# A hybrid decoder layer on eight cores: parameters in the first transfer, 64x64 gate products, attention reordered, residual and last gain by TensorE

## The chip, the cores and the metric

The kernel runs as one program on the 8 cores of one Trainium2 chip (two dies, cores 0 to 3 and 4 to 7). Nothing is exchanged between cores. The metric is the device time of the slowest core in microseconds (us). Engines are named as in the profile: PE (TensorE; PEld its weight loads), DVE (VectorE), ACT (ScalarE), POOL (GpSimd), SP (SyncE, which here only issues transfers).

## The reference

One decoder layer on 512 rows of width 1024. A recurrent branch (RG-LRU) and a dilated attention read the same normalised input; their outputs are normalised, projected, and added to the input; an MLP and a last norm follow. All of it is float32.

```python
u = rms_norm(h, norm1_g); z = u @ w_in
q, k, v, xl, gl = split(z)
attn = dilated_attention(rope(q), rope(k), v)
lru = gelu(gl) * rg_lru(causal_conv(xl))     # 8 gate blocks of 64x64 for r, 8 for i
h = h + concat(rms_norm(attn, g_a), rms_norm(lru, g_l)) @ w_out
u = rms_norm(h, norm2_g)
h = h + square(relu(u @ w_mlp_up)) @ w_mlp_down
out = rms_norm(h, final_g)
```

## The kernel before, in words

Each core owns 64 of the 512 rows and computes all 1024 columns for them. Keys, values and the recurrence need earlier rows too, so each core works on a window of 512 rows for the recurrence and 384 for the keys and values. All weights pass through every core: about 52 MB. Products of the input side (keys, recurrent input, values) are done as three fast passes on split operands (high times high, high times low, low times high, each 128x512); products of the core's own rows (query and gate input, w_out, both MLP matrices) take the raw float32 weights, as two 64-column halves side by side (`two_halves`, L374 to L379).

Every engine has one hand-written list of instructions, kept apart by semaphores; an engine runs its list strictly in order, so the order in which the functions are called is the schedule.

SP (L225 to L291) issues the parameters (28 KB, L259), then eight blocks of the start stream (each 512 KB: 128 input channels for 512 rows, and the key weights of the same channels, L227), then weights in units of 1 MB into 18 slots, each reused when its reader is done. `xo` (L282) is the residual input, `final_gain` (L284) the last norm's gain, broadcast to 64 rows.

PE (its list is L611 to L656) goes through: 12 warming products; `keys` by eight blocks of channels; `lru_input` for the four blocks of 128 recurrent channels; `own_input`; then, mixed, `gates(c)` (two 128x128 by 512 products in float32, weights with zeros off the two 64x64 blocks), `turn_keys` and `turn_own` (transposes), `scores(p)` for four pairs of heads in two banks of PSUM, `values_of`, `turn_probs`, `lru_sum`, `weighted_values`, `output`; then the MLP as eight groups of eight products, `up` and `down`, and last `add_halves` for the last norm's sum of squares.

What hangs on what around the change: `gates(c)` waits for DVE's `conv(c)` and for ACT's tanh of the gates before (L477). DVE's list (from L998) has, in this order, the evacuation of the turned keys and of the turned query (`evacuate_own`, L921), the gate arithmetic of blocks 0 and 1, a split of V's weights, `recurrence(0)`, `score_max` of pairs 0 and 1 (L973), `recurrence(1)`, `conv(2)` (L937). `scores(2)` waits for `score_max(0)`, as it takes its bank. ACT evacuates the turned probabilities (L745) and V's three tiles (L706). `weighted_values(0)` waits for all three tiles of V (L522). In the last stretch DVE adds the residual to the down product (`y`, L1096), ACT squares and sums, PE adds the two halves, DVE makes the mean, POOL its power, and DVE and ACT scale half of the columns each (L1103, L834).

## Time and profile before

| | us |
|---|---|
| median of 3 runs (lowest, highest) | 181.02 (180.92, 182.25) |
| the profiled execution | 181.56 |
| its span on the slowest core (core 3) | 179.5 |
| spans of the eight cores | 170.1 to 179.5 |

| engine of core 3 | busy us | share of the span |
|---|---|---|
| PE | 168.1 | 94% |
| PEld | 91.2 | 51% |
| DVE | 68.2 | 38% |
| ACT | 63.8 | 36% |
| POOL | 16.1 | 9% |

A span runs from a core's first instruction to its last; the execution's time also holds what lies around it (2.0 us here). The profile's transfers moved 52.17 MB at a mean of 291 GB/s. An engine's busy share is a mean over stages with different limits, so the stages are read one by one, on the slowest core and on others of the eight.

### The profile page before, as it was taken

The page shows a single profiled execution, that of the slowest core. Times are in us where ns is not written, and L with a number is a line of the kernel's source. Part 1 is how long each engine was busy: PE and PEld are TensorE (multiplying, and loading weights), DVE is VectorE, ACT ScalarE, POOL GpSimd, SP SyncE. Part 2 cuts the span into 40 slices and gives each one's busy share as a digit, 9 for nine tenths or more (in the row PEclk, how much of TensorE's full clock was granted, in tenths as well). Part 3 has the DMA queues.
Part 4 walks back from the last instruction along what each step waited for, and adds up shares of the span by engine and source line. Part 5 has one row for each costly group of instructions (what it writes and reads, how often), then busy time and mean ns, then how long its engine had stood idle before and what let it go on. Part 6 is the DMA issues. An engine that isn't in the chain of part 4 may idle for free.

```text
span 179.5 us, 1865 instructions; the slowest of 8 cores (170.1 to 179.5 us)
## 1 busy us (share of the span) xinstructions
PE 168.1 (94%) x706; PEld 91.2 (51%) x706; DVE 68.2 (38%) x131; ACT 63.8 (36%) x101; POOL 16.1 (9%) x44
## 2 busy tenths in 40 slices
PE   7799999999689999999999799999999999999960
PEld 7688878743448776688774233333333333233210
DVE  0399695566788897955401600000000000000030
ACT  3697664123969854886321101110011001110011
POOL 2000004800210000031501010000000000000001
PEclk9999999999979999999999998888888888888886
DMA  5999999999999999608999999999999999997002
GB/s 104 311 313 319 322 345 360 329 326 343 345 345 347 343 340 350 217 4 239 290 312 267 370 365 329 336 343 356 340 343 369 334 345 338 356 330 241 0 0 58
DMA packets 8823, 52.17 MB, mean 291 GB/s; under 512 B 1136, under 2 KB 1520, under 8 KB 3312
## 3 DMA queue, kind: packets, MB, share of 16 engines
q1 hardware_dynamic: 8736, 51.94, 86.9%
q10 hardware_dynamic: 80, 0.13, 0.2%
q8 instruction: 5, 0.08, 0.2%
q14 instruction: 2, 0.02, 0.1%
HBM read 51.81 MB, written 0.26 MB: 290 GB/s over the span
## 4 chain that ended last, share of the span: by engine, by line
issue 39%; DMA 24%; PE 22%; SPq 5%; DVE 3%; ACT 3%; POOL 1%; POOLq 0%; DVEq 0%; ACTq 0%
DMA raw<-w_stream_dram 16%; DMA xo<-x_own_dram 8%; SPq L227 2%; PE ps L392 2%; PE ps L389 2%; PE ps L395 2%; PE ps L371 2%; PE ps L373 2%; PE ps L372 2%; ACT split L678 2%; PE ps L378 2%; PE ps L485 2%; SPq L230 2%; PE ps L484 2%; PE ps L509 1%
## 5 line engine op out<-in xcount | busy, mean ns | idle before, releaser
L378 PE MATMUL ps<-raw,f 128*64 128x512 f32 x64 | 34.4, 700 | 0.0
L379 PE MATMUL ps<-raw,f 128*64 128x512 f32 x64 | 34.4, 700 | 0.0
L379 PE MATMUL ps<-raw,u 128*64 128x512 f32 x64 | 34.3, 689 | 0.0
L378 PE MATMUL ps<-raw,u 128*64 128x512 f32 x64 | 34.3, 689 | 0.0
L1096 DVE TENSOR_TENSOR y<-ps,h 128x512 f32<-128x512 f32 x1 | 0.7, 692 | 66.4 <-PE ps L379 66.4
L378 PEld LDWEIGHTS ps<-raw,f 128*64 128x64 f32 x64 | 10.0, 157 | 22.6 <-issue 22.6
L378 PEld LDWEIGHTS ps<-raw,u 128*64 128x64 f32 x64 | 9.4, 153 | 19.8 <-issue 19.6
L389 PE MATMUL ps<-split,u_hi 128*128 128x512 f32 x48 | 14.6, 412 | 1.1 <-ACT split L685 1.1
L371 PE MATMUL ps<-u_hi,split 128*128 128x512 f32 x32 | 14.5, 452 | 0.0
L824 ACT ACTIVATE f<-ps 128x512 f32<-128x512 f32 x4 | 2.4, 598 | 33.5 <-PE ps L570 33.5
L395 PE MATMUL ps<-split,u_lo 128*128 128x512 f32 x48 | 13.5, 390 | 0.0
L373 PE MATMUL ps<-u_hi,split 128*128 128x512 f32 x32 | 12.8, 399 | 0.0
L372 PE MATMUL ps<-u_lo,split 128*128 128x512 f32 x32 | 12.7, 396 | 0.0
L389 PEld LDWEIGHTS ps<-split,u_hi 128*128 128x128 f32 x48 | 8.8, 188 | 3.8 <-ACT u_hi L682 1.3
L855 DVE TENSOR_TENSOR split<-raw,split 128x2048 fp32r<-128x2048 f32 (+1 forms) x5 | 9.2, 1861 | 3.2 <-ACT split L678 3.2
L937 DVE SCALAR_TENSOR_TENSOR hidden<-conv_in,params,hidden 128x512 f32<-128x512 f32 x12 | 9.0, 751 | 2.9 <-ACT hidden L714 2.7
L395 PEld LDWEIGHTS ps<-split,u_lo 128*128 128x128 f32 x48 | 9.0, 188 | 2.0
L379 PEld LDWEIGHTS ps<-raw,f 128*64 128x64 f32 x64 | 10.0, 157 | 0.0
L308 POOL TENSOR_TENSOR rstd<-mean_sq,minus_half 128x1 f32<-128x1 f32 x4 | 2.2, 549 | 85.3 <-DVE mean_sq L996 85.3
L819 ACT ACTIVATE z_rows<-ps,rstd 128x512 f32<-128x512 f32 x4 | 2.8, 689 | 19.2 <-PE ps L379 19.2
L379 PEld LDWEIGHTS ps<-raw,u 128*64 128x64 f32 x64 | 9.4, 153 | 0.0
L678 ACT ACTIVATE split<-raw 128x2048 fp32r<-128x2048 f32 (+1 forms) x5 | 7.7, 1563 | 4.0 <-DMA raw<-w_stream_dram 4.0
(144 smaller groups left out, 257.5 us busy)
## 6 DMA issues: line engine op xcount, KB each, us to landing
raw<-w_stream_dram SPq DMA_DIRECT2D x43, 1024.0 KB, 23.3
xk<-start_stream_dram SPq DMA_DIRECT2D x8, 512.0 KB, 9.4
raw<-w_stream_dram SPq DMA_DIRECT2D x2, 512.0 KB, 30.0
gate_w<-gate_w_dram SPq DMA_DIRECT2D x1, 512.0 KB, 26.2
xo<-x_own_dram SPq DMA_DIRECT2D x1, 256.0 KB, 14.5
final_gain<-final_g_dram SPq DMA_DIRECT2D x2, 128.0 KB, 14.1
bias<-bias_table_dram SPq DMA_DIRECT2D x1, 196.0 KB, 23.4
consts<-eye_sel_dram SPq DMA_DIRECT2D x1, 128.0 KB, 14.9
```

The lines of the kernel that those rows point to most:

```text
L227: sp.dma_start(xk[:, kb, :, :], start_stream[kb].rearrange("p (e s) -> p e s", e=2)).then_inc(start_in[kb], 16)
L230: sp.dma_start(raw[raw_slot(n)][:, :], w_stream[n]).then_inc(raw_in[raw_slot(n)], 16)
L371: pe.matmul(dst, a_hi, b_hi, start=first, stop=False)
L372: pe.matmul(dst, a_hi, b_lo, start=False, stop=False)
L373: return pe.matmul(dst, a_lo, b_hi, start=False, stop=last)
L378: pe.matmul(dst[0:OWN, :], act, weights[:, first_col:first_col + COLS], start=first, stop=last)
L379: return pe.matmul(dst[OWN:P, :], act, weights[:, first_col + COLS:first_col + 2 * COLS], start=first, stop=last)
L389: pe.matmul(bank(banks_of[kt]), u_hi[:, kb, (kt + 1) * P:(kt + 2) * P], hi, start=first, stop=False)
L395: last = pe.matmul(bank(banks_of[kt]), u_lo[:, kb, (kt + 1) * P:(kt + 2) * P], hi, start=False, stop=last_block)
L678: act.activation(hi[:, cols], raw[raw_slot(n)][:, cols], ACT.Copy).then_inc(hi_done, 1)
L855: dve.tensor_tensor(lo[:, cols], raw[raw_slot(n)][:, cols], hi[:, cols].bitcast(f32), ALU.subtract).then_inc(lo_done, 1)
L937: ins = dve.scalar_tensor_tensor(hidden[:, c % 2, :], conv_in[:, c % 2, j:j + SEQ], params[:, j * CB + c:j * CB + c + 1], hidden[:, c % 2, ...
```

## The change

Six parts. (1) The parameters no longer have a transfer of their own: their 56 columns stand ahead of block 0 in its transfer. One of the 12 warming products goes. (2) The gate weights are kept as 64x64 blocks (256 KB in place of 512 KB) and a gate block is four products of 64x64 by 512, two for each of the two banks. (3) `gates(1)` comes ahead of `turn_own`; all four `scores` follow `lru_input(2)`, in four banks, and DVE does its four maxima together. (4) One block of V's first half comes ahead of `gates(2)`; V's second half is done tile by tile, ACT evacuates each tile when it is done, both remaining turns of probabilities follow it, and `weighted_values` comes ahead of `lru_sum` and of the first half of `output`. (5) The residual enters the down product's bank as a product of the identity with `h`. (6) The last gain arrives as one row of 4 KB and is spread by two products with ones; squares and the gain's multiplication read PSUM; ACT makes the last mean.

```diff
             def load_start(kb):
-                sp.dma_start(xk[:, kb, :, :], start_stream[kb].rearrange("p (e s) -> p e s", e=2)).then_inc(start_in[kb], 16)
+                if kb == 0:
+                    sp.dma_start(start_x[:, 0:PARAMS + 2 * SEQ], start_lead).then_inc(start_in[kb], 16)
+                else:
+                    sp.dma_start(xk[:, kb, :, :], start_stream[kb - 1].rearrange("p (e s) -> p e s", e=2)).then_inc(start_in[kb], 16)
...
-            sp.dma_start(params[:, :], params_in).then_inc(params_sem, 16)
...
-            for hf in range(2):
-                sp.dma_start(final_gain[hf * OWN:(hf + 1) * OWN, :], final_g[:, hf * COLS:(hf + 1) * COLS].to_broadcast([OWN, COLS]))\
-                  .then_inc(final_gain_in, 16)
+            sp.dma_start(gain_row[0:1, :], final_g).then_inc(final_gain_in, 16)
...
+            def values_by_block(kb):
+                if kb == 0:
                     pe.wait_ge(k_evac, KEY_TILES)
                     pe.wait_ge(xl_evac, 3)
+                    pe.wait_ge(max_done, PAIRS)
...
+            def values_by_tile(kt):
...
+                for kb in range(KB // 2, KB):
...
+                    last = three_passes(bank(V_BANKS[kt]), u_hi[:, kb, at], u_lo[:, kb, at], hi[:, cols], lo[:, cols], False, kb == KB - 1)
+                last.then_inc(v_summed, 1)
...
-                pe.matmul(bank(GATE_BANKS[0]), gate_w[:, 0, c, :], hidden[:, c % 2, :], start=True, stop=True)
-                pe.matmul(bank(GATE_BANKS[1]), gate_w[:, 1, c, :], hidden[:, c % 2, :], start=True, stop=True).then_inc(gates_done, 1)
+                for g in range(2):
+                    for e in range(2):
+                        part = slice(e * HEAD_DIM, (e + 1) * HEAD_DIM)
+                        last = pe.matmul(bank(GATE_BANKS[g])[part, :], gate_w[part, g, c, :], hidden[part, c % 2, :], start=True, stop=True)
+                last.then_inc(gates_done, 1)
...
-                if p >= 2:
-                    pe.wait_ge(max_done, p - 1)
-                pe.matmul(bank(SCORE_BANKS[p % 2], KEYS), q_bd[:, p, :], kT[:, p, :], start=True, stop=True).then_inc(scores_done, 1)
+                pe.matmul(bank(SCORE_BANKS[p], KEYS), q_bd[:, p, :], kT[:, p, :], start=True, stop=True).then_inc(scores_done, 1)
...
+            def residual():
+                pe.matmul(bank(DOWN), ident, h[:, :], start=True, stop=False)
+            def spread_gain():
+                pe.wait_ge(final_gain_in, 16)
+                for hf in range(2):
+                    last = pe.matmul(bank(GAIN_SPREAD)[hf * OWN:(hf + 1) * OWN, :], ones[0:1, 0:OWN], gain_row[0:1, hf * COLS:(hf + 1) * COLS],
+                                     start=True, stop=True)
+                last.then_inc(gain_spread, 1)
             def down(p, g):
+                if p == 0:
+                    residual()
+                if p == 1:
+                    spread_gain()
                 pe.wait_ge(f_ready, p + 1)
...
-            keep_warm(2, 12)
+            keep_warm(2, 11)
...
             gate_tanh(2)
             decays(2)
-            exponentials(2)
-            exponentials(3)
+            evacuate_probs(0)
+            evacuate_probs(1)
             gate_tanh(3)
             decays(3)
-            evacuate_probs(0)
-            evacuate_probs(1)
             root(2)
             root(3)
+            evacuate_values(0)
+            evacuate_values(1)
             evacuate_probs(2)
+            evacuate_values(2)
             evacuate_probs(3)
-            for kt in range(KEY_TILES):
-                evacuate_values(kt)
...
-            act.wait_ge(y_ready, 1)
-            act.activation(squares[:, :], y[:, :], ACT.Square, accum_out=sum_sq[:, FIN:FIN + 1]).then_inc(y_squared, 1)
+            act.wait_ge(mlp_used, UNITS - UNIT_MLP)
+            act.activation(squares[:, :], bank(DOWN), ACT.Square, accum_out=sum_sq[:, FIN:FIN + 1]).then_inc(y_squared, 1)
+            act.wait_ge(eps_ready, 1)
+            act.wait_ge(y_summed, 1)
+            act.activation(mean_sq[:, FIN:FIN + 1], bank(HALF_SUM, 1), ACT.Identity, bias=eps[:, :], scale=1.0 / D_MODEL).then_inc(y_mean, 1)
...
-            score_max(0)
-            score_max(1)
+            for p in range(PAIRS):
+                score_max(p)
             recurrence(1)
             gate_output(1)
             conv(2)
...
-            dve.wait_ge(mlp_used, UNITS - UNIT_MLP)
-            dve.tensor_tensor(y[:, :], bank(DOWN), h[:, :], ALU.add).then_inc(y_ready, 1)
-            dve.wait_ge(final_gain_in, 32)
-            dve.wait_ge(y_ready, 1)
-            dve.tensor_tensor(y_out[:, :], y[:, :], final_gain[:, :], ALU.mult).then_inc(y_gained, 1)
-            mean_square(HALF_SUM, FIN, D_MODEL, y_summed, y_mean)
+            dve.wait_ge(gain_spread, 1)
+            dve.tensor_copy(final_gain[:, :], bank(GAIN_SPREAD)).then_inc(gain_ready, 1)
+            dve.wait_ge(y_squared, 1)
+            dve.wait_ge(gain_ready, 1)
+            dve.tensor_tensor(y_out[:, :], bank(DOWN), final_gain[:, :], ALU.mult).then_inc(y_gained, 1)
```

PE's list around the turned keys and query, before (`u_own` is the own rows' input, `k_rows` and `qg_rows` the keys and the query with the gate input, `hidden` the convolution's output):

```order
L379 MATMUL ps<-raw,u_own 64x512
L484 MATMUL ps<-hidden,gate_w 128x512
L485 MATMUL ps<-hidden,gate_w 128x512
L490 MATMUL ps<-consts,k_rows 128x128 x12
L498 MATMUL ps<-consts,qg_rows 128x128 x4
L484 MATMUL ps<-hidden,gate_w 128x512
L485 MATMUL ps<-hidden,gate_w 128x512
L371 MATMUL ps<-u_hi,split 128x512
```

The same place on PE after the change:

```order
L386 MATMUL ps<-raw,u_own 64x512
L503 MATMUL ps<-hidden,gate_w 64x512 x4
L509 MATMUL ps<-consts,k_rows 128x128 x12
L503 MATMUL ps<-hidden,gate_w 64x512 x4
L517 MATMUL ps<-consts,qg_rows 128x128 x4
L378 MATMUL ps<-u_hi,split 128x512
```

The second gate block has moved from behind the turned query to ahead of it. Next, PE's list around the third gate block before (`kT` and `q_bd` make the scores, `split` with `u_hi` and `u_lo` in sweeps of three is a block of V):

```order
L373 MATMUL ps<-u_hi,split 128x512
L509 MATMUL ps<-kT,q_bd 128x384 x2
L484 MATMUL ps<-hidden,gate_w 128x512
L485 MATMUL ps<-hidden,gate_w 128x512
L389 MATMUL ps<-split,u_hi 128x512 x3
```

and after:

```order
L380 MATMUL ps<-u_hi,split 128x512
L396 MATMUL ps<-split,u_hi 128x512 x3
L399 MATMUL ps<-split,u_hi 128x512 x3
L402 MATMUL ps<-split,u_lo 128x512 x3
L503 MATMUL ps<-hidden,gate_w 64x512 x4
L396 MATMUL ps<-split,u_hi 128x512 x3
```

The last two scores have gone from here to earlier, and one block of V stands ahead of the gates. Last, PE's list at the end of V before (`lru_sq` is the recurrent branch's sum, `mix` the output projection, `prob_t` with `values` the weighted values):

```order
L395 MATMUL ps<-split,u_lo 128x512 x3
L534 MATMUL ps<-ones,lru_sq 128x1
L378 MATMUL ps<-raw,mix 64x512
L379 MATMUL ps<-raw,mix 64x512
L378 MATMUL ps<-raw,mix 64x512
L379 MATMUL ps<-raw,mix 64x512
L527 MATMUL ps<-prob_t,values 128x128 x12
```

and after:

```order
L380 MATMUL ps<-split,u_lo 128x512
L535 MATMUL ps<-consts,prob 128x128 x6
L544 MATMUL ps<-prob_t,values 128x128 x12
L551 MATMUL ps<-ones,lru_sq 128x1
L385 MATMUL ps<-raw,mix 64x512
```

Between V's last product and the weighted values there were the sum and two blocks of the output projection; now there are the six transposes of probabilities of pairs 2 and 3.

## Rows read from the trace of the kernel before

**Rows 1.** Cores: span and mean granted TensorE clock of three cores.

```profile
core 0: 170.1 us, clock 0.993
...
core 3: 179.5 us, clock 0.911
...
core 7: 178.9 us, clock 0.909
```

**Rows 2.** Windows of core 3: stretch, length, each engine's busy us, PEclk, DMA share, GB/s.

```profile
110.00:120.00 10.00, 10.00 (x42) 3.33 (x40) 0.00 (x0) 1.29 (x2) 0.00 (x0) 0.81 1.01 345
...
160.00:170.00 10.00, 10.00 (x39) 3.14 (x40) 0.00 (x0) 0.60 (x1) 0.00 (x0) 0.81 0.49 163
```

**Rows 3.** Timeline of core 3, the end: start, us, engine, line, op, [idle before <-releaser].

```profile
172.94 0.69 DVE L1096 TENSOR_TENSOR y<-ps,h 128x512 f32<-128x512 f32 x1 [66.38 <-PE ps L379]
173.67 0.63 ACT L831 ACTIVATE squares<-y 128x512 f32<-128x512 f32 x1 [12.90 <-DVE y L1096]
```

**Rows 4.** Timeline of SP on core 7, its first transfers.

```profile
0.74 0.38 SPq L259 DMA_DIRECT2D params<-params_dram  x1
1.18 4.91 SPq L227 DMA_DIRECT2D xk<-start_stream_dram  x8
```

**Rows 5.** Timeline of ACT on core 7, its first work on block 0.

```profile
7.21 0.72 ACT L682 ACTIVATE u_hi<-xk,params 128x512 fp32r<-128x512 f32 x1 [4.98 <-DMA xk<-start_stream_dram]
```

**Rows 6.** Timeline of ACT on core 3, the same instruction.

```profile
6.17 0.72 ACT L682 ACTIVATE u_hi<-xk,params 128x512 fp32r<-128x512 f32 x1 [3.93 <-DMA xk<-start_stream_dram]
```

**Rows 7.** Timeline of PE on core 7, the first product of the keys.

```profile
8.60 1.52 PE L389 MATMUL ps<-split,u_hi 128*128 128x512 f32 x3 [2.62 <-ACT split L685]
```

**Rows 8.** Windows of core 7 at the start, columns as in rows 2.

```profile
3.00:4.00 1.00, 1.00 (x7) 1.00 (x6) 0.00 (x0) 0.00 (x0) 0.00 (x0) 1.00 0.00 0
...
9.00:11.00 2.00, 2.00 (x6) 1.55 (x5) 1.65 (x4) 1.75 (x3) 0.00 (x0) 0.50 0.95 317
```

**Rows 9.** Timeline of PE on core 7: turned keys, turned query, gate blocks 1 to 3.

```profile
48.82 1.47 PE L490 MATMUL ps<-consts,k_rows 128*128 128x128 f32 x12
50.16 0.66 PE L498 MATMUL ps<-consts,qg_rows 128*128 128x128 f32 x4
50.66 1.02 PE L484 MATMUL ps<-hidden,gate_w 128*128 128x512 f32 x2
51.52 1.02 PE L485 MATMUL ps<-hidden,gate_w 128*128 128x512 f32 x2
...
66.72 1.12 PE L484 MATMUL ps<-hidden,gate_w 128*128 128x512 f32 x2 [0.65 <-DVE hidden L937]
...
72.74 1.13 PE L484 MATMUL ps<-hidden,gate_w 128*128 128x512 f32 x2
```

**Rows 10.** Timeline of PE on core 3, the turned query.

```profile
50.03 0.66 PE L498 MATMUL ps<-consts,qg_rows 128*128 128x128 f32 x4 [2.05 <-POOL qg_rows L328]
```

**Rows 11.** Timeline of ACT on core 7: tanh of gate block 0.

```profile
49.61 0.68 ACT L724 ACTIVATE gate_i<-ps,half_bias 128x512 f32<-128x512 f32 x1
```

**Rows 12.** Timeline of DVE on core 7: query's evacuation, second maximum, third convolution.

```profile
51.26 0.86 DVE L921 COPY q_bd<-ps 64x256 f32<-64x256 f32 x2
...
61.75 0.55 DVE L973 CUSTOM_DVE_ANT_0 prob<-ps,bias 128x384 f32<-128x384 f32 x1
...
64.35 2.32 DVE L937 SCALAR_TENSOR_TENSOR hidden<-conv_in,params,hidden 128x512 f32<-128x512 f32 x3
```

**Rows 13.** Timeline of ACT on core 7: turned probabilities, then V's tiles.

```profile
83.95 0.87 ACT L745 ACTIVATE prob_t<-ps 128x384 f32<-128x384 f32 x2 [1.42 <-PE ps L518]
87.94 1.84 ACT L706 ACTIVATE values<-ps,rstd 128x512 f32<-128x512 f32 x3 [3.12 <-PE ps L395]
```

**Rows 14.** Timeline of PE on core 3 in the MLP: products around one turn.

```profile
158.22 0.70 PE L378 MATMUL ps<-raw,f 128*64 128x512 f32 x1
...
158.74 0.70 PE L378 MATMUL ps<-raw,f 128*64 128x512 f32 x1
...
160.06 0.75 PE L378 MATMUL ps<-raw,f 128*64 128x512 f32 x1
```

More of the change, by code:

```diff
@@ L130, in layer_kernel @@
         gl_arg = sb("gl_arg", [P, CB * OWN])
-        conv_in, hidden, gate_r, gate_i, decay_a, f, z_rows, h, y, y_out, squares = place(
+        conv_in, hidden, gate_r, gate_i, decay_a, f, z_rows, h, final_gain, y_out, squares = place(
             "recurrence", 2 * (5 * SEQ + CONV_WIDTH - 1),
@@ L456, in own_input, with waits @@
                 last.then_inc(own_summed, 1)
-            def values_of(blocks):
-                if 0 in blocks:
-                    pe.wait_ge(own_evac, 3)
+            def values_by_block(kb):
+                if kb == 0:
                     pe.wait_ge(k_evac, KEY_TILES)
                     pe.wait_ge(xl_evac, 3)
-                for kb in blocks:
-                    n = UNIT_V + kb // 4
-                    def waits(what):
-                        if what == "hi" and kb % 4 == 0:
-                            wait_split(n)
+                    pe.wait_ge(max_done, PAIRS)
+                def waits(what):
+                    if what == "hi" and kb == 0:
+                        wait_split(UNIT_V)
+                cols = slice(kb * COLS, (kb + 1) * COLS)
+                hi, lo = hi_lo(UNIT_V)
+                last = three_sweeps(V_BANKS, kb, hi[:, cols], lo[:, cols], waits, v_summed)
+                if kb == KB // 2 - 1:
+                    last.then_inc(v_half, 1)
+            def values_by_tile(kt):
+                if kt == 0:
+                    wait_split(UNIT_V + 1)
+                hi, lo = hi_lo(UNIT_V + 1)
+                for kb in range(KB // 2, KB):
                     cols = slice(kb % 4 * COLS, (kb % 4 + 1) * COLS)
-                    hi, lo = hi_lo(n)
-                    last = three_sweeps(V_BANKS, kb, hi[:, cols], lo[:, cols], waits, v_summed)
-                    if kb == KB // 2 - 1:
-                        last.then_inc(v_half, 1)
+                    at = slice((kt + 1) * P, (kt + 2) * P)
+                    last = three_passes(bank(V_BANKS[kt]), u_hi[:, kb, at], u_lo[:, kb, at], hi[:, cols], lo[:, cols], False, kb == KB - 1)
+                last.then_inc(v_summed, 1)
             def gates(c):
@@ L517, in turn_probs @@
                 for kt in range(KEY_TILES):
-                    last = pe.transpose(bank(SCORE_BANKS[p % 2])[:, kt * P:(kt + 1) * P], prob[:, p, kt * P:(kt + 1) * P], ident)
+                    last = pe.transpose(bank(PROB_TURN[p % 2])[:, kt * P:(kt + 1) * P], prob[:, p, kt * P:(kt + 1) * P], ident)
                 last.then_inc(prob_turned, 1)
@@ L625, in _ @@
             turn_keys(2)
+            gates(1)
             turn_own()
-            gates(1)
             lru_input(2, whole)
-            scores(0)
-            scores(1)
+            for p in range(PAIRS):
+                scores(p)
             lru_input(3, whole)
-            scores(2)
-            scores(3)
+            values_by_block(0)
             gates(2)
-            values_of(range(2))
+            for kb in range(1, KB // 2):
+                values_by_block(kb)
             gates(3)
-            values_of(range(2, 4))
             turn_probs(0)
             turn_probs(1)
-            values_of(range(4, 6))
+            values_by_tile(0)
+            values_by_tile(1)
+            values_by_tile(2)
             turn_probs(2)
             turn_probs(3)
-            values_of(range(6, KB))
+            for p in range(PAIRS):
+                weighted_values(p)
             pe.wait_ge(y_sq_done, 1)
@@ L646, in _ @@
             pe.wait_ge(lru_ready, 1)
-            output(0, range(2))
-            for p in range(PAIRS):
-                weighted_values(p)
-            output(0, range(2, CB))
+            output(0, range(CB))
             pe.wait_ge(att_ready, 2)
@@ L781, in _ @@
             last_tap(2)
-            exponentials(0)
-            exponentials(1)
+            for p in range(PAIRS):
+                exponentials(p)
             last_tap(3)
@@ L1030, in _ @@
             evacuate_lru(2)
-            score_max(0)
-            score_max(1)
+            for p in range(PAIRS):
+                score_max(p)
             recurrence(1)
@@ L1038, in _ @@
             conv(3)
-            normalise(0)
-            normalise(1)
-            score_max(2)
-            score_max(3)
+            for p in range(PAIRS):
+                normalise(p)
             gated_input(2)
             root_argument(2)
-            normalise(2)
-            normalise(3)
             gated_input(3)
@@ L1171 @@
             e = slice(n % 2 * HEAD_DIM, (n % 2 + 1) * HEAD_DIM)
-            gate_w[e, g, n // 2, e] = w[n]
+            gate_w[e, g, n // 2] = w[n]
     eye = np.eye(P, dtype=np.float32)
```

54 lines of the change are left out of this document (30 added, 24 removed).

## Prediction

> **What bounds the kernel now.** The cores are read first, since the slowest sets the time. Two kinds are to be seen [rows 1]: core 0 ends at 170.1 us with a mean granted clock of 0.993, cores 3 and 7 at 179.5 and 178.9 with 0.91. The windows of core 3 say where that comes from [rows 2]: in the MLP PE is granted 0.81 and is busy all the time, while the transfers' share falls to 0.49 between 160 and 170 us: they run out ahead of PE. So in this stage the slow cores are bound by PE alone, and what is added to PE's list in the MLP is added to the time. At the end DVE waited 66.38 us for PE's last product; the addition of the residual starts at 172.94 and ACT's squares at 173.67 [rows 3].
>
> The timelines of the four engines come next, on core 7 rather than on the page's core 3. Core 3 has a wait that core 7 lacks: 2.05 us ahead of the turned query, until POOL has rotated it [rows 10]. On core 7 the turned query follows the turned keys at once (48.82 to 50.16), and PE's only wait between 48 and 90 us is 0.65 us at 66.72, for DVE's third convolution [rows 9]. There the middle is bound by PE, with DVE close behind it. The change must be priced on both cores, and the later one counts.
>
> **The change part by part.** I work out core 7, in the times of the profiled execution, and keep the shift from the start apart.
>
> *Start.* SP issues the parameters at 0.74 and block 0 at 1.18 [rows 4]. Without the first issue block 0 goes out 0.44 us earlier, and its packets no longer queue behind the 28 KB of parameters. One warming product less ends PE's warming about as much earlier, so PE's idle time ahead of the keys (2.62 us [rows 7]) stays near what it was. Bounds: nothing, if the pause in the stream is what counts (0 GB/s from 3 to 4 us [rows 8]); at best block 0 lands as on core 3, 6.17 in place of 7.21 [rows 5, 6], and the 2 us at a granted 0.50 from 9 to 11 us (the lower level of 1.2 GHz) [rows 8] go as well, 1.04 + 1.0 = 2.0 us. Nearest to the row of the issue: -0.6, which is 0.44 and a little for the queue.
>
> *Gate weights.* 256 KB less ahead of later weights; on core 7 nothing that I count waits for them. A gate block took two products of 0.86 each (50.66, 51.52 [rows 9]). Now it is four, of half the rows and half the columns each; if the upper and the lower block run side by side, it is two steps of 0.86: nothing gained, nothing lost. If they run one after another, each of the four gate blocks costs 1.72 more, 6.9 together. I take 0. The Trainium skill's TensorEngine Tiling (Array Packing), section Gotcha 1: PSUM Pressure, says that different row tiles cannot access the same PSUM bank at the same time, and here both row tiles write one bank; no row of before has two row tiles at work, so this stays a rival.
>
> *Gates ahead of the query, scores together.* `gates(1)` can start when tanh of block 0 is done, 49.61 + 0.68 = 50.29 [rows 11], 0.13 after PE is free at 50.16. It ends at 52.01, and the query is turned by 52.7, not 50.8. DVE's evacuation of it starts at 52.8 in place of 51.26: 1.5 us later, and behind it on DVE stands everything up to the third convolution. Two more maxima (0.55 each, a little of it overlapped [rows 12]) stand there too, another 1.0. So the convolution, which started at 64.35 and took 2.32 [rows 12], ends near 69.15 in place of 66.67. PE was ready for `gates(2)` at 66.72 - 0.65 = 66.07 [rows 9]; now with 0.13 and one block of V, which takes (72.74 - 66.72 - 1.72) / 2 = 2.15 [rows 9], at 68.35. Gates start near 69.2, 2.5 later, with 2.15 of work done ahead: +0.3. Bounds: -0.65, if DVE is never late, to +1.2, if nothing of the block hides it.
>
> *Second half of V.* The products are as many. But `weighted_values(0)` waits for all three tiles, and PE comes to it six transposes after V's last product, not after two blocks of the output projection. Twelve transposes take 50.16 - 48.82 = 1.34 [rows 9], so six take 0.67 and pair 2's three 0.33. ACT must first put out turned probabilities of pair 2 (0.87 for two, 0.44 each) and the third tile (1.84 for three, 0.61 each) [rows 13], and pair 2 is turned only 0.33 after the tile. With a tenth for each of three semaphores that is 0.33 + 0.44 + 0.61 + 0.3 = 1.68, so PE waits 1.0. Behind it in PE's list are the whole projection and the MLP; nothing covers it. Bounds 0 to 1.5. `xo` is issued after pair 3 is turned, now behind all of V, but still ahead of the weighted values and the whole projection; I count nothing for it.
>
> *Residual and spread gain.* A float32 product of 512 columns takes 0.86 at full clock [rows 9], 1.05 at 0.81; in the MLP two column halves together take twice the step of 0.52 from 158.22 to 158.74 [rows 14], the same 1.05. The residual is one, the gain two halves side by side. Each is a change of shape; the turn of four transposes between 158.74 and 160.06 adds 0.80 to the step [rows 14], more than its columns need, so I take 1.2 for each: +2.4. Bounds 0, if PE had waited there anyway, to 3.4, if the two halves do not run together. PE does nothing else meanwhile [rows 2], so no cover is seen.
>
> *Tail.* Squares no longer wait for the addition: 173.67 - 172.94 = 0.73 [rows 3]. The mean moves from DVE to ACT; a few hundredths. DVE's gain waits for the squares, but is over before POOL's power is there. -0.7, within 0.5 to 0.8.
>
> *Sum for core 7:* -0.6 + 0.3 + 1.0 + 2.4 - 0.7 = +2.4, so 178.9 becomes 181.3. Core 3 gets the same, less up to its wait of 2.05 [rows 10], which `gates(1)` now fills: near 180. The slowest span goes from 179.5 to 181.3, +1.8. The profiled execution took 181.56, its span and 2.0 us around it, and lies 0.5 above the median; +1.8 on the median of 181.02 is 182.8, the upper edge of what counts as the same.
>
> **The rivals.** (a) *The gates' row tiles are serial.* For it: both write one bank. Against it: they write different partitions. +6.9, 189.7. (b) *The start gives its upper bound*, block 0 landing ahead of the pause and the clock staying at 2.4 GHz. For it: cores 3 and 7 differ by just that [rows 5, 6]. Against it: the pause may move with the first transfer. 1.4 better than taken: core 7 at 179.9, level with core 3 near 180, 181.4 in all. (c) *No wait in the middle*: DVE catches up and the third tile is out in time; -0.3 - 1.0, 181.5. For it: DVE's list has some idle time that I can't place. Against it: rows 12 and 13 leave none. (d) *Not slower: PE's additions in the MLP are hidden*, because PE would wait for weights there. It decides where transfers end after PE; on core 3 they end about 8 us before [rows 2]. 2.4 less: 180.4. (e) *The low clock is not granted*, the slow cores run as core 0 does: about 172. Nothing in the change speaks for it.
>
> **How the numbers follow.** About 1% is what a measurement of this kernel can tell from no change: below 179.2 is faster, above 182.8 slower. Forecast 0.55, its own range 181.3 to 184.3 (0.35 above 182.8, 0.19 within 1%, 0.01 below); (a) 0.09, slower; (b) 0.16 and (c) 0.12, within 1% but for 0.05 of the two, where they come together and more with them, below 179.2; (d) 0.05, with 0.02 below; (e) 0.03, faster. Faster 0.11, within 1% 0.45, slower 0.44. The range leaves out (a), (e) and the far ends: 180.0 to 185.0.
>
> **What would show it.** After the change: block 0's first work on ACT about 0.6 us earlier on every core; gate blocks of 1.7 us (3.4 speaks for a); a wait of PE ahead of the third gate block for DVE's convolution, and one of about 1.1 us ahead of the weighted values for ACT; MLP from its first product to its last 2.4 us longer on cores 3 and 7; ACT's squares right after PE's last product. The prediction is wrong if PE's MLP stretch is not longer, if the clock of the slow cores is another, or if the weighted values on core 7 end more than 1.5 us from where they do now.

## The result, and the profile after

The changed kernel's four timed runs beside the kernel before have a median of 183.87 us (172.58 to 184.45), the kernel before 181.63 (180.92 to 195.21); the ratio is 0.9532, with a 95% interval of 0.9421 to 0.9643, so the change made the kernel faster by 4.7%. The ratio leaves out the runs in which one die ended over 1% behind the other at a lower clock, three of six for the changed kernel, and so it stands below 1 beside a median above before's. The profiled execution took 172.58.

Read first what answers to [rows 1]: span and mean granted clock of cores of the changed kernel.

```profile
core 0: 167.2 us, clock 0.991
...
core 3: 170.0 us, clock 0.985
...
core 7: 170.3 us, clock 0.985
```

Core 7 went from 178.9 to 170.3 and core 3 from 179.5 to 170.0, but core 0, which had the full clock before too, only from 170.1 to 167.2. The windows of core 3 (columns as in [rows 2]) say why: the MLP now runs at a granted 1.00, not 0.81.

```profile
110.00:120.00 10.00, 10.00 (x48) 3.17 (x46) 0.00 (x0) 1.98 (x3) 0.00 (x0) 1.00 1.00 349
160.00:170.00 10.00, 4.39 (x20) 1.21 (x16) 1.04 (x2) 1.46 (x4) 0.55 (x1) 0.92 0.22 72
```

Nothing in the list of instructions sets that clock, so each step has to be read on its own. The timeline of PE on core 7 (start, us, line, operation, idle before), against [rows 7, 9, 14]: first key product; gate blocks 1, 2, 3; weighted values; residual and spread gain, each with the product behind it; the last sum.

```profile
7.31 0.94 PE L396 MATMUL ps<-split,u_hi 128*128 128x512 f32 x3 [1.84 <-ACT split L717]
...
49.64 1.93 PE L503 MATMUL ps<-hidden,gate_w 64*64 64x512 f32 x8
...
68.70 1.93 PE L503 MATMUL ps<-hidden,gate_w 64*64 64x512 f32 x8 [0.67 <-DVE hidden L971]
77.01 1.93 PE L503 MATMUL ps<-hidden,gate_w 64*64 64x512 f32 x8
...
89.61 2.92 PE L544 MATMUL ps<-prob_t,values 128*128 128x128 f32 x24 [0.88 <-ACT prob_t L777]
...
118.02 1.12 PE L610 MATMUL ps<-h,consts 128*128 128x512 f32 x2
119.07 0.64 PE L385 MATMUL ps<-raw,f 128*64 128x512 f32 x1
...
133.70 1.07 PE L616 MATMUL ps<-gain_row,ones 1*64 1x512 f32 x4
134.70 0.64 PE L385 MATMUL ps<-raw,f 128*64 128x512 f32 x1
...
165.16 0.35 PE L579 MATMUL ps<-sum_sq,consts 128*128 128x1 f32 x2 [0.88 <-ACT squares L862]
```

Every added wait and product is there, near its forecast size. What the sum did not have is in two places. The first is the clock. The second is the transfers of a full-clock core: core 1 of the kernel before, the line of its waits and the window from 150 to 160 us,

```profile
PE ps L378 <- DMA raw<-w_stream_dram: 4.7, 6, 1.2
...
150.00:160.00 10.00, 6.68 (x28) 1.88 (x30) 0.00 (x0) 0.43 (x1) 0.00 (x0) 1.00 1.01 351
```

and the same core of the changed kernel:

```profile
PE ps L385 <- DMA raw<-w_stream_dram: 0.2, 1, 0.2
...
150.00:160.00 10.00, 10.00 (x50) 3.36 (x48) 0.00 (x0) 0.94 (x2) 0.00 (x0) 1.00 0.99 352
```

PE, once at full clock, was kept waiting by weights before; in this profile of the changed kernel it hardly is.

### The profile page after: what moved, and what is told of

Its sections match the earlier page's. It is cut to its first block, busy times and chain, and to the rows that moved or that the text cites. A ratio compares the mean times of both kernels' runs of the same rounds, so it can differ in the third digit from the quotient of the medians.

```text
span 170.5 us, 1905 instructions; the slowest of 8 cores (167.2 to 170.5 us)
## 1 busy us (share of the span) xinstructions
PE 158.8 (93%) x726; PEld 87.1 (51%) x726; DVE 68.1 (40%) x130; ACT 63.7 (37%) x102; POOL 16.3 (10%) x45
## 4 chain that ended last, share of the span: by engine, by line
PE 47%; issue 35%; DVE 7%; ACT 5%; DMA 3%; POOLq 0%; POOL 0%; DVEq 0%; ACTq 0%
PE ps L385 10%; PE ps L396 5%; PE ps L399 5%; PE ps L402 5%; PE ps L503 4%; PE ps L378 4%; PE ps L380 4%; PE ps L379 4%; DMA start_x<-start_lead_dram 3%; PE ps L544 2%; DVE hidden L994 1%; DVE hidden L971 1%; DVE prob L1007 1%; PE ps L509 1%; DVE gate_i L992 1%
## 5 line engine op out<-in xcount | busy, mean ns | idle before, releaser
L385 PE MATMUL ps<-raw,u 128*64 128x512 f32 x64 | 28.9, 596 | 0.0
L386 PE MATMUL ps<-raw,u 128*64 128x512 f32 x64 | 28.9, 596 | 0.0
L385 PE MATMUL ps<-raw,f 128*64 128x512 f32 x64 | 28.5, 595 | 0.2 <-DMA raw<-w_stream_dram 0.2
L386 PE MATMUL ps<-raw,f 128*64 128x512 f32 x64 | 28.5, 595 | 0.0
L385 PEld LDWEIGHTS ps<-raw,f 128*64 128x64 f32 x64 | 8.4, 137 | 18.8 <-issue 17.7
L385 PEld LDWEIGHTS ps<-raw,u 128*64 128x64 f32 x64 | 8.4, 137 | 16.1 <-issue 15.9
L378 PE MATMUL ps<-u_hi,split 128*128 128x512 f32 x32 | 13.5, 422 | 0.0
L396 PE MATMUL ps<-split,u_hi 128*128 128x512 f32 x36 | 11.1, 419 | 2.3 <-ACT split L717 2.3
L380 PE MATMUL ps<-u_hi,split 128*128 128x512 f32 x32 | 12.7, 395 | 0.0
L402 PE MATMUL ps<-split,u_lo 128*128 128x512 f32 x36 | 10.8, 408 | 0.0
L971 DVE SCALAR_TENSOR_TENSOR hidden<-conv_in,start_x,hidden 128x512 f32<-128x512 f32 x12 | 9.0, 752 | 2.9 <-ACT hidden L746 2.7
L396 PEld LDWEIGHTS ps<-split,u_hi 128*128 128x128 f32 x36 | 6.9, 196 | 4.8 <-ACT u_hi L714 2.5
L894 DVE TENSOR_TENSOR k_lo<-start_x,split 128x512 fp32r<-128x512 f32 x8 | 5.5, 686 | 8.6 <-ACT split L717 8.6
L386 PEld LDWEIGHTS ps<-raw,f 128*64 128x64 f32 x64 | 8.4, 137 | 0.0
```

Source lines behind the costliest of these rows:

```text
L378: pe.matmul(dst, a_hi, b_hi, start=first, stop=False)
L380: return pe.matmul(dst, a_lo, b_hi, start=False, stop=last)
L385: pe.matmul(dst[0:OWN, :], act, weights[:, first_col:first_col + COLS], start=first, stop=last)
L386: return pe.matmul(dst[OWN:P, :], act, weights[:, first_col + COLS:first_col + 2 * COLS], start=first, stop=last)
L396: pe.matmul(bank(banks_of[kt]), u_hi[:, kb, (kt + 1) * P:(kt + 2) * P], hi, start=first, stop=False)
L402: last = pe.matmul(bank(banks_of[kt]), u_lo[:, kb, (kt + 1) * P:(kt + 2) * P], hi, start=False, stop=last_block)
```

## The experiments

Each run lists span and clock of its eight cores. From this three numbers are read for each kernel: in how many pairs of neighbouring cores (0 and 1, 2 and 3, 4 and 5, 6 and 7) the mean clock was under 0.95 ("low pairs"), and the median span of the full-clock cores and of the low-clock cores (some pairs with a mean under 0.88 count as low, but are left out of the medians). Over all runs told of here 184 of 920 pairs were low, and always both cores. Comparisons are made at one clock and, unless said otherwise, on one chip. Two theories are followed: A, the change bears on the clock, and at full clock the transfers bind; B, the clock is chance, and products bind at both clocks. Each expectation says anew what its letters stand for.

### Which part does what

First the change once more, without its tail, without its new order, and the tail alone.

`same_again` has no edit.

> The changed kernel unchanged, to count how often each core falls to the low clock beside the kernel before on the same chip. Theory A (the change decides: it makes the low granted clock of 0.81 in the MLP rarer): about 1 core in 6 at a mean clock near 0.91, as in its first six runs (8 of 48), and about half of the cores of the kernel before. Theory B (chance of chip and hour): the two kernels show like shares here. In both, cores of like clock compare as in the first traces: full-clock cores near 167 to 171 us against 170 to 173 for before, low-clock cores near 181.3 to 182.5 against 178 to 179.5.

`no_tail`, from the changed kernel:

```diff
             def down(p, g):
-                if p == 0:
-                    residual()
-                if p == 1:
-                    spread_gain()
...
+            dve.tensor_tensor(y[:, :], bank(DOWN), h[:, :], ALU.add).then_inc(y_ready, 1)
```

> The change without the residual product, the gain spread and the shorter tail. Low-clock cores: the two products (1.2 each at 0.81) go and the tail's 0.7 comes back, so 1.7 us under the changed kernel (about 180). Full-clock cores: theory A (the transfers bind the MLP at full clock): 0.25 MB more to move and the long tail back, 0 to 1.4 slower than the changed kernel; theory B (products bind there too): 1.3 faster. The share of low-clock cores as in the changed kernel if the reorder or the start decides it, as in before if the tail does.

`no_reorder`, from the changed kernel:

```diff
+            turn_own()
             gates(1)
-            turn_own()
...
-            for p in range(PAIRS):
-                weighted_values(p)
+            values_of(range(6, KB))
             pe.wait_ge(y_sq_done, 1)
```

> The change with the order of before in the middle (scores, V, weighted values) but with the new start, the 64x64 gates and the new tail. Low-clock cores: the waits of the middle (0.3 and 1.0) go, so about 1.3 us under the changed kernel (180.5). Full-clock cores: theory A (transfers bind; the reorder lets them resume about 2 us earlier after their pause near 76 us): 1 to 2 us slower than the changed kernel; theory B (products bind): 1.3 faster. Share of low-clock cores near that of before if the reorder decides it.

`tail_alone` makes the lines taken out in `no_tail` the only change to the kernel before.

> The kernel before with the residual product, the gain spread and the shorter tail alone. Low-clock cores: plus 2.4 minus 0.7, so 1.7 us over the kernel before. Full-clock cores: theory A (transfers bind, 0.25 MB less to move and a shorter tail): 0.7 to 1.4 faster than before; theory B (products bind): 1.3 slower. Share of low-clock cores as in before unless the tail decides it.

| (chip 1) | low pairs | full-clock cores | low-clock cores | median time |
|---|---|---|---|---|
| before | 12 of 44 | 174.9 | 179.55 | 181.64 |
| same_again | 1 of 24 | 171.1 | 181.3 | 174.32 |
| no_tail | 2 of 24 | 172.3 | 178.9 | 176.64 |
| no_reorder | 4 of 24 | 172.3 | 180.95 | 180.11 |
| tail_alone | 13 of 32 | 172.6 | 181.0 | 184.32 |

The tail costs low-clock cores 1.45 alone and 2.4 within the change; full-clock cores gain 2.3 and 1.2 by it. So the full-clock cores moved the way A said, and the same edit is a loss at one clock and a gain at the other. The new order costs 0.35 at the low clock, not 1.3, and gains 1.2 at the full. (Within the change the low-clock figures are thin: `same_again` has two low-clock cores, `no_tail` four, `no_reorder` eight.) The price of the two products at 0.81 stands in the timeline of PE on core 6 of `tail_alone`, a low-clock core: 1.27 from the residual to the next product, 1.20 for the gain.

```profile
118.46 1.34 PE L595 MATMUL ps<-h,consts 128*128 128x512 f32 x2
119.73 0.75 PE L380 MATMUL ps<-raw,f 128*64 128x512 f32 x1
...
137.54 1.27 PE L601 MATMUL ps<-gain_row,ones 1*64 1x512 f32 x4
138.74 0.75 PE L380 MATMUL ps<-raw,f 128*64 128x512 f32 x1
```

Low pairs are common in `before` and `tail_alone` and rare in the three others, which share the new start and the 64x64 gates. When does the clock fall? Windows of core 2 of the kernel before (columns as in [rows 2]): with the MLP, which this core enters at 101.68 us after a stretch in which PE waits for `h`; it stays low to the end.

```profile
100.00:105.00 5.00, 4.49 (x20) 1.60 (x20) 1.75 (x7) 0.72 (x2) 0.00 (x0) 1.00 0.99 324
105.00:110.00 5.00, 5.00 (x22) 1.80 (x22) 0.16 (x1) 0.08 (x1) 0.55 (x1) 0.86 1.02 362
110.00:115.00 5.00, 5.00 (x22) 1.68 (x20) 0.00 (x0) 0.81 (x2) 0.00 (x0) 0.81 1.00 331
```

One mark of a core's place there is its sum for the second norm (`add_halves`, in the first MLP group). On all 22 low-clock cores of the profiles PE still has 1.00 when it is made, so the low clock has not yet moved it; here the same core 2, its sum and two windows after it:

```profile
105.26 0.38 PE L562 MATMUL ps<-sum_sq,consts 128*128 128x1 f32 x2
...
105.50:106.00 0.50, 0.50 (x4) 0.25 (x5) 0.16 (x1) 0.00 (x0) 0.08 (x1) 1.00 1.16 360
106.50:107.00 0.50, 0.50 (x4) 0.17 (x2) 0.00 (x0) 0.00 (x0) 0.00 (x0) 0.81 1.01 377
```

In the kernel before the cores of the two low pairs make it 0.52 and 0.72 us apart, those of the full pairs 0.95 and 1.21; in the changed kernel the four distances are 1.54 to 2.78. (The times of each core count from its own first instruction, so a distance holds as far as both start together.) That gave theory A a mechanism to test: a pair falls when its cores enter the MLP together. The widest distance, cores 0 and 1 of the changed kernel:

```profile
103.95 0.38 PE L579 MATMUL ps<-sum_sq,consts 128*128 128x1 f32 x2
...
106.73 0.38 PE L579 MATMUL ps<-sum_sq,consts 128*128 128x1 f32 x2
```

`start_alone`, from the kernel before:

```diff
-            sp.dma_start(params[:, :], params_in).then_inc(params_sem, 16)
...
-            keep_warm(2, 12)
+            keep_warm(2, 11)
```

> The kernel before with the new start alone (parameters in the first block's transfer, 11 warming products). So far the cores fall to 0.81 in pairs (0 and 1, 2 and 3, ...) from the first MLP products on: 12 of 44 pairs of the kernel before and 13 of 32 of the tail alone, against 11 of 96 in the three kernels that have the new start (both gate forms too). Theory A (the new start sets the two cores of a pair apart, first key products 1.0 to 1.9 us apart in the changed kernel against 0.06 to 1.0 before, and a pair whose cores reach the MLP within about 0.9 us of each other is the one that falls): low pairs as rare as in the changed kernel, at most 1 in 8. Theory B (the 64x64 gates or chance): about 1 in 4. Full-clock cores 0 to 0.6 under before, low-clock cores too.

`gates_alone`:

```diff
-        gate_w = sb("gate_w", [P, 2, CB, P])
+        gate_w = sb("gate_w", [P, 2, CB, HEAD_DIM])
```

> The kernel before with the 64x64 gate blocks alone. Low pairs: theory A (start): as in before, about 1 in 4. Theory B (gates): at most 1 in 8. Full-clock cores (theory A: transfers bind there): 0.26 MB less at 345 GB/s, so 0.75 us under before; rival (products bind): no change. Low-clock cores: no change within 0.5 by both.

`reorder_alone` has the hunks that `no_reorder` takes back, on the kernel before.

> The kernel before with the new order of the middle alone. Low-clock cores: plus 0.3 and 1.0 by the prediction, so up to 1.3 over before's 179.3 (by no_reorder against the changed kernel it was 0.4). Full-clock cores: theory A (transfers bind, and resume about 2 us earlier after their pause): 1 to 2 us under before's; theory B (products bind): 1.3 over. Low pairs 1 in 4 to 1 in 3 unless the order decides it; then at most 1 in 8.

| | low pairs | full-clock cores | low-clock cores | median time |
|---|---|---|---|---|
| before (chip 2) | 29 of 92 | 174.75 | 179.3 | 181.41 |
| start_alone | 6 of 24 | 174.1 | 179.25 | 181.67 |
| gates_alone | 13 of 32 | 174.9 | 179.1 | 181.4 |
| before (chip 3) | 30 of 92 | 174.7 | 179.1 | 181.26 |
| reorder_alone | 8 of 32 | 172.7 | 179.65 | 181.88 |

No part alone makes low pairs rare: theory A was wrong on the start (6 of 24, where it said at most 3), and theory B on the gates. The profile of `start_alone` shows why the start alone doesn't: PE on core 0 (first three rows) and core 1 (last three), first key product, turned query, second norm's sum.

```profile
5.84 1.48 PE L393 MATMUL ps<-split,u_hi 128*128 128x512 f32 x3
...
50.19 0.66 PE L502 MATMUL ps<-consts,qg_rows 128*128 128x128 f32 x4 [2.13 <-POOL qg_rows L332]
...
106.47 0.38 PE L566 MATMUL ps<-sum_sq,consts 128*128 128x1 f32 x2
...
8.02 1.62 PE L393 MATMUL ps<-split,u_hi 128*128 128x512 f32 x3 [1.96 <-ACT split L689]
...
51.11 0.65 PE L502 MATMUL ps<-consts,qg_rows 128*128 128x128 f32 x4
...
106.61 0.38 PE L566 MATMUL ps<-sum_sq,consts 128*128 128x1 f32 x2
```

The start sets them 2.18 apart, the leader gives it back waiting 2.13 for the query (the wait of [rows 10]), and they enter the MLP 0.14 apart: this pair was low. In the changed kernel core 0 starts its keys at 5.85 and core 1 at 7.53, neither waits for the query, and they are 2.78 apart. The gates' 0.26 MB bought nothing at the full clock, where 0.75 was expected (174.9 against 174.75), and 0.2 at the low one. The tail saves about as many bytes and gained 2.3 at full clock, so its bytes alone may not be the reason; no run shows what is.

Whether transfers bind at full clock was tried directly. `fewer_bytes`, from the kernel before:

```diff
-                if n < UNITS - 1:
+                if 18 <= k < 22:
+                    sp.dma_start(raw[slot][:, 0:UNIT // 4], w_stream[n, :, 0:UNIT // 4]).then_inc(raw_in[slot], 16)
+                elif n < UNITS - 1:
```

> The kernel before, with a quarter alone of four of the later MLP weight units loaded (3 MB less; the products run on what lies there, so this part of the MLP is computed from other weights). Theory A (transfers bind the MLP of a full-clock core of the kernel before): the 3.4 to 4.7 us of waits for weight units near the end go, full-clock cores 3 to 4.5 us under before's (170 to 172), low-clock cores within 0.5 of before's (179.3). Theory B (products bind at both clocks): no change at either.

With 3 MB of weights left out, full-clock cores took 167.6 against 174.7, low-clock cores 179.0 against 179.1 (chip 3; low pairs 7 of 24, median 181.0). At full clock before was bound by transfers, by more than forecast (7.1 us, not 3 to 4.5); at the low clock it was not at all. B fell here.

### Distance, or what stands ahead of the MLP

`skew_odd` and `delay_all`, from the kernel before (this is `delay_all`; `skew_odd` lacks the second branch):

```diff
+            odd = pe.snap(pe.partition_id() % 2)
             pe.wait_ge(consts_ready, 1)
...
+            with pe.If(odd):
+                keep_warm(2, 6)
+            with pe.If(1 - odd):
+                keep_warm(2, 6)
             for g, (kind, p) in enumerate(GROUPS):
```

> The kernel before, and ahead of the MLP six warming products (about 2.5 us) on the odd cores alone, by a branch on the core's number; nothing left out. Theory A (cores of a pair that reach the MLP together are those that fall): the cores of a pair are now 1.5 to 3.5 us apart and low pairs all but go, at most 1 in 12, so the median time falls under before's in spite of the added work. Theory B (the start, or anything ahead of the MLP, decides, not the distance): low pairs as in before, about 1 in 4, and the median is 1 to 2.5 us over before's.

> The control of the last: the same six products on every core, by the same branch. Theory A (distance): low pairs as in before, about 1 in 4, and the median 1 to 2.5 us over before's. If the added products or the branch themselves ward off the low clock, low pairs go here too and the last run shows nothing of distance.

The answer was the reverse of what was expected: 14 of 56 low pairs in `skew_odd` (median 182.31), 2 of 48 in `delay_all` (179.93), 29 of 92 in before beside them (181.41). It left two readings: six products only brought other pairs together, or it isn't distance but the products ahead of the MLP, on both cores, in place of a pause. `skew_far` (20 products on odd cores) and `fill_gap` take these apart. `fill_gap`:

```diff
                 for i in range(CB):
+                    keep_warm(2, 1)
                     pe.wait_ge(h_ready, i + 1)
```

> As skew_odd, with 20 products on the odd cores (about 5.3 us) in place of 6. skew_odd kept its low pairs (14 of 56), but all with the odd core 0.3 to 1.6 us longer, so it may only have brought other pairs together; delay_all lost its low pairs (2 of 48) though some of its pairs stood 0.3 to 0.5 us apart. Theory A (a pair falls when its two cores enter the MLP within about a microsecond): no natural distance (up to 3 us) makes up 5.3, so low pairs go, at most 1 in 15, and odd cores end about 5 later. Theory B (one core that enters the MLP at full rate straight from its pauses takes the pair down): the even cores still do, low pairs as in before or skew_odd, 1 in 4 to 1 in 3.

> The kernel before with one warming product (0.27 us) ahead of each of the four waits for h just before the MLP (waits of 0.46, 0.39 and about 0.3 us), on all cores. Theory C (delay_all lost its low pairs since its products take the place of a pause ahead of the MLP): low pairs rarer here too, at most 1 in 8, at times per core within 0.5 of before's. Theory D (it was the 1.6 us of lighter work ahead of the first weight products, or the later start): low pairs as in before, 1 in 4 to 1 in 3.

`skew_far`: 0 of 48 low pairs, in its profile the second norm's sum at 106.95 on core 0 and 112.55 on core 1, median 180.25, 1.0 under before's in spite of 4.7 us of added work on four cores. `fill_gap`: 4 of 52 (before: 30 of 92), full-clock cores 175.15 and low-clock cores 179.25 against 174.7 and 179.1, median 180.13. Both had an effect, so both were tried on the changed kernel. Whether it is the filled pause that counts, no run separates: in `delay_all` the waits for `h` stay, and the six products come behind them, after a pause of their own (PE on core 6):

```profile
99.96 0.59 PE L557 MATMUL ps<-consts,h 128*128 128x128 f32 x2 [0.46 <-DVE h L1082]
100.93 0.79 PE L557 MATMUL ps<-consts,h 128*128 128x128 f32 x2 [0.38 <-DVE h L1082]
102.11 1.60 PE L609 MATMUL ps<-ones 128*128 128x128 f32 x12 [0.40 <-issue]
```

So "filled pauses" below is the name of the edit, a few added products just ahead of the MLP on all cores. `new_aligned` makes both cores of a pair start their keys later, so that the lead of one shrinks:

```diff
-            keep_warm(2, 11)
+            keep_warm(2, 26)
```

> The changed kernel with 26 warming products in place of 11, so that TensorE is busy until about 11.6 us and neither core of a pair starts its key products ahead of the other (5.7 to 6.3 against 7.2 to 7.6 us in the changed kernel). Theory A (distance within the pair decides): cores of a pair reach the MLP within about 0.9 us of each other and fall again, at least 1 pair in 3; the median goes to 183 or more. Theory B (something else of the change wards the low clock off): low pairs at most 1 in 8 as in the changed kernel, median near 178 (3 to 4 us for the later start).

`new_filled` and `filled_again` are the changed kernel with the line of `fill_gap`, `same_third` is the changed kernel, `new_fewer` has the edit of `fewer_bytes`, and `aligned_filled` has the edits of `new_aligned` and `fill_gap`.

> The changed kernel with one warming product ahead of each of the four waits for h, as fill_gap. Theory C (they keep the low clock away, as in fill_gap: 4 pairs of 52 against 30 of 92): at most 1 pair in 24, full-clock cores within 0.5 of the changed kernel's, so a median near 174 in which runs at 183 are rarer than in same_third. Rival: no difference in the share of low pairs to same_third.

> The changed kernel unchanged, beside the three others on the same chip: full-clock cores 169 to 171.5, low-clock cores 181.3 to 181.6, low pairs 1 in 10 (5 of 48 so far).

> The changed kernel with a quarter alone of four of the later MLP weight units loaded (as fewer_bytes; this part of the MLP is computed from other weights). If the full-clock cores of the changed kernel are bound by products, they stay within 0.5 of the changed kernel's (171); if by transfers, they fall by 1 us or more. Either way they should end 1.5 to 2.5 us over fewer_bytes' 167.6, since without a wait for transfers the products and the waits of the middle that were added (1.0 and 1.0, 0.3 and 1.0, less 0.7 and 0.6) are paid in full.

> new_aligned (26 warming products at the start) with one product ahead of each of the four waits for h. Theory C (the filled pauses keep the low clock away by themselves): low pairs at most 1 in 8 though the cores of a pair stand as near as in new_aligned, median near 174.5. Theory D (distance alone decides): low pairs 1 in 2 as in new_aligned (16 of 32), median 183 or more.

> new_filled once more: theory C at most 1 low pair in 24 and a median of 174 to 174.6; theory D 1 in 10 as in the changed kernel, so 1 to 3 of 6 runs near 183.5.

| | low pairs | full-clock cores | low-clock cores | median time (lowest, highest) |
|---|---|---|---|---|
| before (chip 4) | 7 of 44 | 175.1 | 179.05 | 179.74 (177.83, 197.45) |
| same_third | 2 of 24 | 171.2 | 181.65 | 174.83 (173.86, 183.99) |
| new_aligned | 16 of 32 | 171.2 | 182.3 | 184.55 (174.03, 185.07) |
| new_filled | 0 of 24 | 170.75 | none | 174.44 (174.25, 175.40) |
| new_fewer | 2 of 32 | 169.35 | 181.85 | 174.19 (172.50, 184.42) |
| before (chip 5) | 8 of 44 | 174.65 | 179.1 | 180.65 (178.19, 182.67) |
| aligned_filled | 0 of 24 | 172.1 | none | 175.58 (174.24, 176.74) |
| filled_again | 0 of 24 | 170.8 | none | 174.74 (173.88, 176.03) |

`new_aligned` brings the low clock back. The first key products of a pair are 0.13 to 0.97 apart in its profile, against 0.97 to 1.91 in the changed kernel's. Shown are spans and clocks of four of its cores, then PE's second-norm sum on core 4 and on core 5, 0.31 apart, then windows of core 4:

```profile
core 4: 182.0 us, clock 0.918
core 5: 181.6 us, clock 0.918
core 6: 169.2 us, clock 0.996
core 7: 171.3 us, clock 0.990
...
106.44 0.38 PE L579 MATMUL ps<-sum_sq,consts 128*128 128x1 f32 x2
...
106.13 0.38 PE L579 MATMUL ps<-sum_sq,consts 128*128 128x1 f32 x2
...
104.00:108.00 4.00, 4.00 (x20) 1.39 (x18) 0.16 (x1) 0.00 (x0) 0.55 (x1) 0.97 0.97 322
108.00:112.00 4.00, 4.00 (x18) 1.24 (x16) 0.00 (x0) 0.69 (x1) 0.00 (x0) 0.81 1.03 363
```

`aligned_filled` has its cores 4 and 5 still closer, 0.07 apart, and keeps the full clock; the same rows:

```profile
106.62 0.38 PE L580 MATMUL ps<-sum_sq,consts 128*128 128x1 f32 x2
...
106.69 0.38 PE L580 MATMUL ps<-sum_sq,consts 128*128 128x1 f32 x2
...
104.00:108.00 4.00, 4.00 (x22) 1.45 (x20) 0.16 (x1) 0.00 (x0) 0.55 (x1) 1.00 0.99 324
108.00:112.00 4.00, 4.00 (x22) 1.29 (x18) 0.00 (x0) 0.69 (x1) 0.00 (x0) 1.00 0.99 344
```

So each keeps most pairs at full clock by itself: a wide distance (`skew_far`, 0 of 48 low, while six products on one core of a pair left 14 of 56) and products added on both cores (4 of 52 low in `fill_gap`; 0 of 24 in `aligned_filled`, against 16 of 32 in `new_aligned` on another chip). Over the 14 profiles without filled pauses, delays on all cores or 20 products, 11 of the 17 pairs within 0.90 us of each other were low and none of the 39 further apart. The 17 divide again: all nine pairs within 0.68 us were low, and two of the eight from 0.69 to 0.90. With added products on both cores (`delay_all`, `fill_gap`, `filled_again`, `aligned_filled`) nine profiled pairs were within 0.68 us, and none was low.

The version with filled pauses is faster than the kernel before: 12 runs between 173.88 and 176.03, ratios to before 0.9756 (0.970 to 0.9812) and 0.9739 (0.9667 to 0.9811). At full clock it is level with the changed kernel. What it seems to add is that none of its 48 pairs fell. On chip 4 that is 0 of 6 runs with a low pair against 2 of 6 in `same_third`, too few to tell; over all chips 7 of 72 pairs fell in the changed kernel's 18 runs (0 of 12 runs against 6 of 18, which by chance alone, all six falling among the 18 of 30, would come 18·17·16·15·14·13 / (30·29·28·27·26·25) = 0.03 of the time).

## Why the prediction was wrong

The step that failed is the first one: "in this stage the slow cores are bound by PE alone, and what is added to PE's list in the MLP is added to the time". That holds for a core at 0.81, but the row behind it came from one execution, and the sum ("178.9 becomes 181.3") took the low clock of cores 3 and 7 as a property of those cores. In the run above they ran the MLP at 1.00 and ended at 170.0 and 170.3. Rival (e), "the low clock is not granted", about 172, is what came, with a chance of 0.03; against it stood "Nothing in the change speaks for it". Two rows could have spoken, though neither tied them to the clock: [rows 5, 6] show the start of block 0 differing by 1.04 us between cores, [rows 10] the wait in which a leading core gives a lead back, and the change touches both. That the median of the four timed runs, 183.87, lies in the forecast's range is luck: three of the four had a low pair, and two later sets of six runs have medians of 174.32 and 174.83.

Step by step, on core 7 unless said otherwise:

- *Start, -0.6.* Mis-sized. ACT's first work on block 0 comes at 5.93, 1.28 earlier than in [rows 5], the first key product 1.29 earlier than in [rows 7]; over the eight cores ACT's work is 0.33 to 2.75 earlier, not 0.6 on every core. The 0.50 from 9 to 11 us stayed, so rival (b) came in half. As a gain in time the start is worth nothing at the low clock (`start_alone` 179.25 against 179.3). What it does change is the distance between neighbouring cores: their first key products are 0.97 to 1.91 apart, 0.06 to 1.03 before. The rows, ACT first:

```profile
5.93 0.72 ACT L714 ACTIVATE u_hi<-start_x 128x512 fp32r<-128x512 f32 x1 [3.69 <-DMA start_x<-start_lead_dram]
...
9.00:11.00 2.00, 2.00 (x6) 1.61 (x5) 1.50 (x3) 2.00 (x4) 0.00 (x0) 0.50 0.99 313
```

- *Gate blocks, 0.* Right: 1.93 for a block, where two serial row tiles would take about 3.4. Rival (a) fell. The Trainium skill's TensorEngine Tiling (Array Packing), Gotcha 1: PSUM Pressure, says that row tiles cannot access one bank at a time; two row tiles that write one bank in different partitions ran side by side here.
- *Gates and scores, +0.3; weighted values, +1.0.* The waits came as told: 0.67 for the third convolution, 0.88 for the turned probabilities. The turn of `h` starts at 101.25, 1.14 later than before (0.7 by the sum); over the eight cores its median moves by 0.5, from 100.0 to 100.5. What a low-clock core pays for the whole order is less than the forecast's 1.3: 0.35 and 0.55 in the two runs that isolate it.
- *Residual and gain, +2.4.* Right at the low clock (1.27 and 1.20) and at the full one in PE's own time (1.05 and 1.00), but there PE had time to spare: rival (d) holds for the cores that it wasn't priced on.
- *Tail, -0.7.* Right: the last sum waits 0.88 for the squares where it waited 1.6.
- *The sum, +2.4 for a low-clock core.* Near for that case: low-clock cores went from 179.25 (162 cores of 79 runs) to 181.5 (14 cores of 18 runs), and the changed kernel's six runs with a low pair took 183.5 to 184.5, above the forecast of 182.8. In part this is luck: the start gained nothing in place of 0.6, the order cost about 0.5 in place of 1.3, and the two misses nearly cancel. The four parts alone add up to 1.75 (-0.05, -0.2, 0.55 and 1.45).
- *What had no term:* the full-clock core. It was bound by transfers before (`fewer_bytes`), and the change brings it from 174.9 to 171.1 (`same_again`): the tail takes 2.3 off by itself and the order 2.0, together more than the whole. Transfers still hold 1.85 (`new_fewer` against `same_third`). That the order gains by letting the transfers resume sooner is argued, not shown, and what the tail gains by is open.

So the gain has two parts. In runs without any low pair the time went from a median of 179.32 (20 runs of before) to 174.22 (12 of the changed kernel). And such runs became the rule: 20 of 79 before, 12 of 18 after. Left open is how much of the kept distance is due to the new order and how much to the smaller gate transfer. `no_reorder` has the start and the smaller transfer without the order: its leading cores wait 0.41 to 1.29 for the query again, its pairs enter the MLP 0.81 to 2.41 apart, and 4 of 24 fell, between 6 of 24 for the start alone and 2 of 24 with the order too (`no_tail`). These counts are too small to divide the effect. Why between 0.69 and 0.90 us some pairs fall and others don't is not known either, nor by what way distance or added products keep the clock.

## What to carry to other kernels

Before pricing an edit on the slowest core, ask whether its clock is the edit's to keep: list span and clock of every core over several runs, and make the sum once for each clock, with the transfers as the bound of the faster one. A few cheap products just ahead of a long stretch of products, or a distance between neighbouring cores, can be worth more than they cost: `fill_gap` and `skew_far` only add work, and the median of the kernel before fell by 1.1 and 1.0 us. An effect of an experiment in the wrong direction (`delay_all` here) is the next thing to test, on both kernels.

## What was not expected of the hardware

The clock of 0.81 is granted to pairs of neighbouring cores: 184 of 920 pairs, never one core alone, and pairs of one die often differ (in `new_aligned` cores 4 and 5 at a mean of 0.918, 6 and 7 at 0.996 and 0.990). The Trainium skill's TensorE: Matmul & The Clock Gate, section Seeing it yourself, speaks of a peak-current limit that takes a whole die to 13/16 of 2.4 GHz. The level agrees (0.81); the unit in these runs is the pair, and 12 of the changed kernel's 18 runs had no low pair on either die. Twelve low pairs, of before and of variants of it, had cores at means of 0.80 to 0.84 and spans of 188 to 198; none was profiled, so when their clock fell isn't known.
